# A mixture-of-experts step: two splits held back for the first row gather, and chunks put ahead of turning at both ends of the expert loop

## The diff under test

In front of the loop, VectorE waits on a new semaphore `s_begun`, which GpSimd's own work on the first gather raises, before it splits chunks 2 and 3. The second gather and the ring load of chunk 8 (and so all loads behind it) wait until the first gather has landed. For block 0 the turn of the activated rows moves from before block 1's gate and up products to behind their second chunk. Behind the loop, three of the last four chunks are split ahead of the last result copy and of the splits of the turned rows.

```diff
             def load(c0, it, src, a):
+                if c0 == RING:
+                    sp.wait_ge(s_xg[0], 16)
                 if c0 >= RING:
                     sp.wait_ge(s_lo, c0 - RING + 1 + PER_LOOP * it)
...
                 g.sem_inc(s_issued, 1)
+                if n0 == 1:
+                    g.wait_ge(s_xg[0], 16)
                 g.indirect_dma_start(row_buf[b][:, :], None, normed_dram[:, :],
                                      bass.IndirectOffsetOnAxis(ap=idx_cur[b][:, 0:1], axis=0),
-                                     bounds_check=T - 1, oob_is_err=False).then_inc(s_xg[b], 16)
+                                     bounds_check=T - 1, oob_is_err=False,
+                                     **({"engine_sem": s_begun} if n0 == 0 else {})).then_inc(s_xg[b], 16)
...
                 step(3, it)
+            for m in range(DN_CHUNKS - 1):
+                high(dn_chunk(1, last=True) + m, nit)
             result(0, nit)
             h_high(1, nit)
-            for m in range(DN_CHUNKS):
-                high(dn_chunk(1, last=True) + m, nit)
+            high(dn_chunk(1, last=True) + DN_CHUNKS - 1, nit)
             result(1, nit, last=True)
...
             select(0, 0)
+            dve.wait_ge(s_begun, 1)
             for c in range(EARLY, PARTS):
                 low_part(c, 0)
             x_low(0, 0)
...
                 step(3, it)
+            for m in range(DN_CHUNKS - 1):
+                low_part(dn_chunk(1, last=True) + m, nit)
             h_low(1, nit)
-            for m in range(DN_CHUNKS):
-                low_part(dn_chunk(1, last=True) + m, nit)
+            low_part(dn_chunk(1, last=True) + DN_CHUNKS - 1, nit)
...
-            def gate_up(i0, it):
+            def gate_up(i0, it, between=None):
                 i = i0 + 2 * it
                 pe.wait_ge(s_x_lo, i + 1)
                 for k in range(K):
+                    if between is not None and k == 2:
+                        between()
...
             turn_x(1, 0)
-            turn_h(0, 0)
             gate_up_bias(1, 0)
-            gate_up(1, 0)
+            gate_up(1, 0, between=lambda: turn_h(0, 0))
```

More of the change, by code:

```diff
@@ L248, in hybrid_moe_step @@
         s_issued = sem("s_issued")
+        s_begun = sem("s_begun")
         s_chain = sem("s_chain")
```

## What the kernel has to compute

```python
# 512 prompt rows and 64 sample rows, D = 1024, float32
xn = rmsnorm(x, g_mix)
proj = xn @ w_in                                  # pooling mixer and conv module inputs
h = x + concat(y_pool, y_conv) @ w_out
hn = rmsnorm(h, g_moe)
logits = hn @ w_router + b_router                 # 32 experts
top_val, top_idx = top_k(logits, 4); gate = softmax(top_val)
# rows sorted by expert and padded to blocks of 128; one expert to a block
def expert_block(xblk, e):
    gu = xblk @ w_gate_up[e] + b_gate_up[e]       # 1024 x 2048
    g, up = minimum(gu[:, :1024], 7), clip(gu[:, 1024:], -7, 7)
    hdn = (up + 1) * (g * sigmoid(1.702 * g))
    return hdn @ w_down[e] + b_down[e]            # 1024 x 1024
x = h + sum of gate-weighted expert rows
y = rmsnorm(x, g_final)
```

## The kernel as it stood

| what | value |
|---|---|
| median of 3 runs | 1477.82 us (1476.16 to 1479.31) |
| profiled execution | 1477.51 us, its span 1475.5 us |
| PE busy, share of the span | 1371.3 us, 93% |
| DVE busy | 1268.5 us, 86% |
| ACT busy | 917.2 us, 62% |
| granted TensorE clock, whole span | 0.967 |
| one `low_part` of a chunk (L754, DVE) | 2289 ns |
| one `high` of a chunk (L508, ACT) | 1916 ns |
| `h_low` of the last block (L882, DVE, at 1410.81 us) | 1.22 us |
| SyncE's list of four ring loads, first issue to last | 24.31 us from 233.99 us |
| granted clock 266 to 270, 296 to 300, 1415 to 1420 us | 0.50 |

### Its profile

The page is one execution under the profiler, slowest core; times in us unless marked ns, Lnnn a source line. Parts: engine busy times, 40 slices in busy tenths (PEclk is TensorE's granted clock), DMA queues, the critical chain, the costliest instruction groups (busy, mean ns, idle before and its releaser), DMA issues.

```text
span 1475.5 us, 18259 instructions
## 1 busy us (share of the span) xinstructions
PE 1371.3 (93%) x6212; PEld 1102.8 (75%) x6212; DVE 1268.5 (86%) x1012; ACT 917.2 (62%) x651; POOL 197.4 (13%) x96
## 2 busy tenths in 40 slices
PE   5999995799999999999999999999999999999960
PEld 5775443578888888888888888888888888888840
DVE  2789857679999999999999999999999999999938
ACT  3001253457777777777777777777777777777732
POOL 1000000001111111111111111111111111111100
PEclk9999997899999999999999999999999999999985
DMA  9303025678999999999999999999999999999718
GB/s 301 109 1 119 6 65 202 257 283 353 363 357 369 368 372 369 370 366 370 368 364 363 370 377 361 366 368 370 368 367 368 368 373 371 365 368 374 294 53 298
DMA packets 100783, 452.73 MB, mean 307 GB/s; under 512 B 13114, under 2 KB 25946, under 8 KB 66763
## 3 DMA queue, kind: packets, MB, share of 16 engines
q1 hardware_dynamic: 89120, 426.39, 74.2%
q0 software_dynamic: 9776, 19.70, 3.6%
q10 hardware_dynamic: 1867, 6.38, 1.2%
HBM read 446.30 MB, written 22.33 MB: 318 GB/s over the span
## 4 chain that ended last, share of the span: by engine, by line
PE 91%; DVE 3%; issue 2%; DMA 2%; ACT 1%; SPq 0%; DVEq 0%; ACTq 0%; POOLq 0%
PE ps L1165 70%; PE ps L1010 6%; PE ps L1037 5%; PE ps L1150 2%; PE ps L1175 2%; PE ps L1158 2%; DVE h L945 2%; PE ps L1192 1%; PE ps L977 1%; DMA h<-in_x_sample_dram 1%; PE ps L1100 1%; PE ps L1063 1%; DMA row_bufs<-normed_rows_dram,idx_cur 1%; DVE h L935 0%; DMA ring<-choice_rows_dram 0%
## 5 line engine op out<-in xcount | busy, mean ns | idle before, releaser
L754 DVE TENSOR_TENSOR w_lo<-ring_more,w_hi 128x2048 fp32r<-128x2048 f32 x192 | 435.5, 2289 | 51.4 <-ACT w_hi L508 49.9
L754 DVE TENSOR_TENSOR w_lo<-ring,w_hi 128x2048 fp32r<-128x2048 f32 x192 | 435.7, 2288 | 42.8 <-ACT w_hi L508 41.4
L508 ACT ACTIVATE w_hi<-ring_more 128x2048 fp32r<-128x2048 f32 x192 | 364.5, 1916 | 115.5 <-PE ps L1165 115.5
L508 ACT ACTIVATE w_hi<-ring 128x2048 fp32r<-128x2048 f32 x192 | 364.7, 1915 | 106.4 <-PE ps L1165 106.4
L1165 PE MATMUL ps<-w_hi,x_hi 128*128 128x512 f32 x1024 | 274.9, 390 | 2.4 <-DVE x_lo L877 2.4
L1165 PE MATMUL ps<-w_lo,x_hi 128*128 128x512 f32 x1024 | 274.5, 390 | 0.0
L1165 PE MATMUL ps<-w_hi,x_lo 128*128 128x512 f32 x1024 | 274.0, 389 | 0.0
L1165 PEld LDWEIGHTS ps<-w_hi,x_hi 128*128 128x128 f32 x1024 | 192.9, 189 | 43.0 <-DVE x_lo L877 2.8
L1165 PEld LDWEIGHTS ps<-w_lo,x_hi 128*128 128x128 f32 x1024 | 192.8, 188 | 40.2
L1165 PEld LDWEIGHTS ps<-w_hi,x_lo 128*128 128x128 f32 x1024 | 192.5, 188 | 40.1
L414 POOL DMA_INDIRECT choice_rows_dram<-y_sb,row_cur x32 | 90.2, 2820 | 941.1 <-issue 874.9
(11 more groups left out here) (210 smaller groups left out, 968.5 us busy)
## 6 DMA issues: line engine op xcount, KB each, us to landing
ring<-in_w_gate_up_dram SPq DMA_DIRECT2D x128, 1024.0 KB, 8.2
ring_more<-in_w_gate_up_dram SPq DMA_DIRECT2D x128, 1024.0 KB, 8.0
ring<-in_w_down_dram SPq DMA_DIRECT2D x64, 1024.0 KB, 6.1
ring_more<-in_w_down_dram SPq DMA_DIRECT2D x64, 1024.0 KB, 6.2
ring<-choice_rows_dram SPq DMA_DIRECT2D x8, 1024.0 KB, 7.6
ring<-in_w_in_dram SPq DMA_DIRECT2D x12, 512.0 KB, 7.4
wout<-in_w_out_dram SPq DMA_DIRECT2D x1, 4096.0 KB, 14.9
h<-in_x_prompt_dram SPq DMA_DIRECT2D x4, 512.0 KB, 5.3
```

The lines of the kernel that those rows point to most:

```text
L508: act.activation(out=w_hi[:, c0 % PARTS, :], in_=raw(c0), func=ACT.Copy).then_inc(s_hi, 1)
L754: dve.tensor_tensor(w_lo[:, c0 % PARTS, :], raw(c0), w_hi[:, c0 % PARTS, :].bitcast(F32), ALU.subtract).then_inc(s_lo, 1)
```

## Forecast, written ahead of the run

TensorE was taken to limit the loop, which the change leaves alone; outside it, 3.1 (gather) + 0 (moved turn) + 0.7 (end) = 3.8 us off 1477.82 gave 1474.0 us, range 1471.8 to 1476.8 us.

## On the chip

The kernel needs nearly the same time, 0.38% less.

The changed kernel took 1471.73 us, the median of 20 runs (1469.33 to 1475.2), against 1476.84 us for the kernel before in the same runs (1475.4 to 1480.22). The ratio is 0.9962, 95% interval [0.9955, 0.9969], so it is faster, by some 5 us. Further on, a gain with an interval in brackets is worked out from such a ratio; it can lie up to 0.9 us from the difference of the two medians (here 0.9962 makes 5.6 us, the medians 5.1). The predicted 1474.0 us lies 2.3 us above that, and the time is just under the low end of the range, 1471.8 us.

A forecast was written before the change was run, and what follows sets the result against it.

The forecast's parts named there:

- the gather: First row gather, before the loop: with splits, loads and second gather held back, it lands near 258.7 us, 3.1 us earlier.
- the end: Behind the loop: three chunks split ahead let TensorE's last products start sooner; counted as 0.7 us.
- The held splits: At the first gather: VectorE's two splits, 2 times 2.29 us, run from about 255.4 to 260 us and cost nothing.
- the later loads: After the first gather: chunks 8 and 9 come later, but are needed only some 25 us behind the first turn.
- The moved turn: Block 0's turn: block 1's gate and up products wait for the same low part, so only the order changes; counted 0.
- The feared loss: Block 1: later turn delays ScalarE's high part, TensorE waits for the fifth chunk, about 1478.5 us; no chance of its own.
- the order of VectorE's work: At the end: after three splits VectorE reaches the turned rows at 1412.6 us, ending them at 1413.8; 0.4 us earlier.
- an earlier rise of TensorE's clock: At the end: the clock, 0.50 from 1415 to 1420 us, may rise earlier, making the gain up to 1.3 us.

## Review

### Why the prediction was right on the gather and too small at the end

**The measured outcome and its main cause.** The change makes the kernel 5.1 us faster (1476.84 to 1471.73 us). The main cause is the first row gather, for which everything waits between the routing and the expert products: from the copy of its indices to the landing of the rows it took 8.40 us before and 5.25 us after, 3.15 us less. Holding VectorE's two splits back until GpSimd has issued the gather, and nothing else, already brings the landing to 5.25 us after the copy, and with that alone the kernel was 2.4 us faster (1.0 to 3.7). The second cause is the end, 1.9 us: with only the three chunks put ahead there, the stretch from the last turn of gathered rows to the last result copy took 30.48 us in place of 32.38, and the kernel was 1.3 us faster (0.1 to 2.7).

**The gather: the size was right.** The prediction took 4.3 us, the quickest gather of the trace, for the first one too, and reckoned 3.1 us; 3.15 was measured. The held splits cost nothing, as it said: in the changed kernel they ran from 251.01 to 255.5 us, and VectorE's next work came at 257.25 us. Nor did the later loads, though the first of them (chunk 8) was wanted a little sooner than the 25 us behind the first turn that the prediction took: ScalarE split it 20.8 us behind that turn, after the same idle time as before, 0.80 us. The prediction held splits, loads and second gather responsible together, and here the runs are sharper. GpSimd's own work took 2.30 us beside the splits and 1.09 us ahead of them, 1.2 us. It looks held up rather than slowed: wherever in a split of 2.3 us GpSimd's work on a gather began, it ended 0.9 to 1.0 us after that split. Begun 0.94 us into the split it took 2.30 us; a second gather begun 0.27 us into one took 2.92 us, and one begun 1.70 us into one 1.49 us. The other 1.9 us were in the transfer behind it, which fell from 5.10 to 3.17 us with the hold alone, although the second gather was then issued right in it and the splits ran beside it. What went away were the two 1 MB loads that the splits release: with the splits held they were issued at 258.21 us, 0.8 us before the landing. With the splits left beside the gather and only the second gather and the loads waiting, the transfer took 3.15 us but GpSimd's part 2.31. So these two waits buy nothing at the landing once the splits are held; whether they bring something behind it no run shows, as the hold and the end were not run together without them. That loads lengthen such a transfer shows at the third gather too: with no load beside it, as in the kernel before, the transfer behind GpSimd's work took 3.3 us; in the changed kernel the delayed loads run beside it, and it takes 5.5 us, for which nothing waits.

On GpSimd's part the Trainium skill, page "SBUF — State Buffer", section "SBUF: two separate sides", says that VectorE and GpSimd share a pair of SBUF ports under an exclusive lock, which a VectorE operation with two SBUF inputs takes against a GpSimd operation that reads SBUF. The trace agrees in that the splits, with two SBUF inputs, go with 2.30 us and their absence with 0.99 to 1.09 us; the lock itself no run here shows. For the transfer the Trainium skill, page "DMA: Bandwidth & Descriptors", section "Anatomy of one DMA — SWDGE (gpsimd) path", has a fit of 2.0 us and the bytes at 436 GB/s. By that page of the Trainium skill the estimate for these 512 KB is 3.2 us, and the undisturbed transfer took 3.17 us behind GpSimd's work.

**The moved turn: counted 0, and no run shows more.** For moving the turn of block 0's activated rows behind block 1's second chunk the prediction said that block 1's products wait for the same low part as the turn did, so that only the order changes. With the turn moved alone the kernel took 1478.53 us against 1478.12 us, ratio 1.0003 [0.9993, 1.0012]. The feared loss did not come: that the later turn holds up ScalarE's and VectorE's splits until TensorE waits for a chunk. Behind the moved turn TensorE did the remaining 72 products in one piece, 16.43 us.

**The end: the step that failed.** For splitting three of the last four chunks ahead of the turned rows the prediction counted 0.7 us: 0.4 us by the order of VectorE's work, and of the 0.9 us more that an earlier rise of TensorE's clock might bring, a third. The end measured 1.9 us: 0.65 us by the order and 1.25 us by the clock. So the order was as foreseen and a little undersized; the term that failed is the clock's, counted at 0.3 us and at most 0.9, where 1.25 us came. Before, TensorE's bias products stood alone, with a wait of 2.06 us behind them, and 0.50 was granted from that wait until past 1420 us, 8 us after they began. With the splits done ahead, bias and products follow without a gap, and the clock is at its upper level 4 us after TensorE's restart.

The two sizes are confirmed by a trace in which only one of the two differs. With the end as before, and only the second gather and the loads held until the first gather had landed, the clock happened to rise early: the stretch took 31.11 us, 1.27 us less than before and 0.64 us more than with the new order. That the new order is what brings the early rise is shown less firmly: the stretch had it in all four traces with the new order (30.45 to 30.48 us) and in one of four with the old (32.38, 32.46, 32.48 and 31.11 us).

**The sum.** With the measured sizes, 3.15 + 0 + 1.9 = 5.05 us, close to the 5.1 us between the medians. That they meet so closely is partly luck: the ratio of the runs makes 5.6 us (4.6 to 6.6), the same kernel run once more was 4.7 us faster (2.8 to 6.6), and the two traces of the whole change show 3.8 and 4.7 us less than before from the index copy on. Of what is missing there, 0.9 and 0.2 us lie between the landing and the last turn of gathered rows, which took 1135.5 and 1134.8 us, before 1134.6. In the longer one the granted clock came back to its upper level 9.6 us after the landing, before 8.5 us; whether the change has a part in that stays open. The prediction's 1474.0 us also started from the median of three runs, 1477.82 us; twenty runs gave 1476.84. So 1.0 us of the distance of 2.3 us is the base and 1.2 us the part of the end that was not counted (1.9 - 0.7).

### What to carry to other kernels

When a short indirect gather stands between two stages, look at what runs beside it and what that work sets off: a split in another engine's list held up GpSimd's work by 1.2 us and released loads that cost the transfer 1.9 us more. Hold the filler work, not the loads, if the filler is what releases them. And where an engine restarts after an idle time, count the low-clock stretch as a term of its own: here the clock's earlier rise, with a gap of 2 us closed in TensorE's restart, gave twice as much as starting the work sooner, but an early rise was also seen once with the gap left in.

### What the runs showed of the hardware that had not been expected

The start of the program, which the change does not touch, ends anywhere from 248.66 to 253.77 us in eight traces, with no tie to the kernel: the moved turn alone, which gains nothing, has the earliest. One part of it is TensorE's clock around 135 us. The granted clock and the chain there, first in the kernel before, where 48 products take 22.48 us:

```profile
134.00:138.00 4.00, 4.00 (x6) 1.71 (x7) 4.00 (x8) 0.00 (x0) 0.00 (x0) 0.61 0.24 96
```

```profile
133.84 22.48 PE ps L1037 x48
```

and in the first trace of the changed kernel, where the same 48 take 20.84 us at the full clock:

```profile
134.00:138.00 4.00, 4.00 (x11) 1.85 (x10) 4.00 (x7) 0.00 (x0) 0.00 (x0) 1.00 0.00 0
```

```profile
131.29 20.84 PE ps L1046 x48
```

In the second trace of the changed kernel they take 22.54 us again. So 1.6 us come and go with the execution, and two single traces of a change of this size must be compared stretch by stretch: their spans differed by 8.3 us, of which 4.5 us (253.41 - 248.89) lay ahead of the first instruction that the change can reach.

The clock's return at the end is not tied to the code alone either. With only the second gather and the loads held until the first gather had landed, and the end as before, the products restarted after the same gaps as before, and yet the fourth group of them ran at the full clock, 2.7 us after they began (1414.24 to 1416.96 us), where before it took 5.3 us.
